# Scattering each expert's results with one indirect transfer that skips empty places

## The edit

The two stores of ScalarE are gone. GpSimd issues one indirect transfer per expert over the 128 half rows of `yo` (2 KB each), behind the gather of a later expert; places without a token carry an index out of bounds and are skipped. The indices are made in the routing stage by two small matmuls and a few VectorE operations. The blanking in the scan covers all 48 blocks instead of the 16 of the overflow: 24 transfers of 512 KB instead of 8.

```diff
--- before.py
+++ after.py
@@ -1664,7 +1664,7 @@
                 conv.states_may_come(sp)
                 sp.dma_start(sst[:, :, :], io["ssm_state"]).then_inc(s["sload"], 16)
                 sp.wait_ge(s["zeroed"], 1)
-                for i in range(NE * CAP, NBLK * CAP, P):
+                for i in range(0, NBLK * CAP, P):
                     sp.dma_start(k.y_rows[i:i + P, :].rearrange("p (c f) -> p c f", c=4),
                                  zeros[:, :].unsqueeze(1).to_broadcast([P, 4, 256])).then_inc(s["stored"], 16)
                 for g in range(2):
@@ -1678,7 +1678,7 @@
                     if b == NB - 3:
                         sp.wait_ge(s["y"], N)
                         out_ahead.load(sp)
-                sp.wait_ge(s["stored"], 16 * (1 + NB - out_ahead.KEPT + OVB * CAP // P))
+                sp.wait_ge(s["stored"], 16 * (1 + NB - out_ahead.KEPT + NBLK * CAP // P))
                 sp.wait_ge(conv.x_loaded, 16)
                 sp.wait_ge(conv.stored, 16)
 
@@ -2622,6 +2622,7 @@
         self.layer = layer
         self.tok = k.sb(f"route{layer}_tok", [CAP, NBLK], I32, ctx=ctx)
         self.slot = k.sb(f"route{layer}_slot", [P, 2, TT], I32, ctx=ctx)
+        self.half_row = k.sb(f"route{layer}_half_row", [P, NE], I32, ctx=ctx)
         self.weight = k.sb(f"route{layer}_weight", [P, 2, TT], ctx=ctx)
         self.more = k.sb(f"route{layer}_more", [1, 1 + OVB], I32, ctx=ctx)
         self.w = k.sb(f"route{layer}_w", [P, KT, 36], ctx=ctx)
@@ -2638,7 +2639,7 @@
     nc, io = k.nc, k.io
     nm = f"rt{layer}_"
     names = ("iota", "tr", "trc", "lt", "ltc", "lg", "e_in", "e_out", "mask", "rank", "pair", "slots",
-             "own_d", "own_p", "done", "mats", "tok")
+             "own_d", "own_p", "done", "mats", "tok", "sums", "twice")
     s = {n: k.sem(nm + n) for n in names}
     stored = [k.sem(f"{nm}stored{i}") for i in range(TT)]
     with ExitStack() as ctx:
@@ -2654,6 +2655,8 @@
         block_id = sb("block_id", [P, NBLK])
         row_id = sb("row_id", [P, CAP])
         tok_id = sb("tok_id", [P, TT])
+        half_id = sb("half_id", [P, NE])
+        sums = sb("sums", [CAP, NE])
         full = sb("full", [P, MAXQ])
         valid = sb("valid", [P, TT])
         t1, t2, t3, t4 = (sb(f"t{i}", [P, TT, 1]) for i in range(4))
@@ -2694,11 +2697,13 @@
                 own.did(nc.gpsimd.iota(expert[:, :], [[1, NE]], base=0, channel_multiplier=0, **kw))
                 own.did(nc.gpsimd.iota(block_id[:, :], [[1, NBLK]], base=0, channel_multiplier=0, **kw))
                 own.did(nc.gpsimd.iota(row_id[:, :], [[1, CAP]], base=0, channel_multiplier=0, **kw))
+                own.did(nc.gpsimd.iota(half_id[:, :], [[2 * CAP, NE]], base=0, channel_multiplier=2, **kw))
                 own.did(nc.gpsimd.iota(tok_id[:, :], [[P, TT]], base=0, channel_multiplier=1, **kw))
                 own.did(nc.gpsimd.iota(full[:, :], [[CAP, MAXQ]], base=CAP, channel_multiplier=0, **kw))
                 own.step(nc.gpsimd.memset(valid[:, :], 1.0))
                 own.step(nc.gpsimd.affine_select(out=valid[:, :], in_=valid[:, :], pattern=[[-P, TT]], base=T - 1,
                                                  channel_multiplier=-1, compare_op=ALU.is_ge, fill=0.0))
+                own.step(nc.gpsimd.tensor_scalar(half_id[CAP:P, :], half_id[CAP:P, :], float(1 - 2 * CAP), None, ALU.add))
                 own.step(nc.gpsimd.tensor_scalar(tok_id[:, :], tok_id[:, :], -BIG, None, ALU.add))
                 pool.sem_inc(s["iota"], 1)
                 for i in range(TT):
@@ -2766,6 +2771,11 @@
                         last = nc.tensor.matmul(sl_ps[:, :], row_hot[0:m, i, t, :], blk_hot[0:m, i, t, :],
                                                 start=(i == 0 and t == 0), stop=(i == 1 and t == TT - 1))
                 last.then_inc(s["slots"], 1)
+                pe.wait_ge(s["sums"], 1)
+                for h in range(2):
+                    last = nc.tensor.matmul(sl_bank[h * CAP:(h + 1) * CAP, 2 * CAP:2 * CAP + NE], k.ident[0:CAP, 0:CAP],
+                                            sums[:, :], start=True, stop=True, skip_group_check=True)
+                last.then_inc(s["twice"], 1)
 
             @block.scalar
             def _(act):
@@ -2915,6 +2925,7 @@
 
 
                 V.tensor_scalar(r.tok[:, :], sl_ps[:, :], BIG, None, ALU.add).then_inc(s["tok"], 1)
+                V.tensor_copy(sums[:, :], sl_ps[:, 0:NE]).then_inc(s["sums"], 1)
 
                 step(V.tensor_reduce(t1[:, :, :], g4[:, :, :], AX_X, ALU.max))
                 step(V.tensor_reduce(t2[:, :, :], g4[:, :, :], AX_X, ALU.add))
@@ -2925,6 +2936,10 @@
                 step(V.tensor_tensor(t2[:, :, :], t2[:, :, :], g_top[:, :, :], ALU.mult))
                 for i in range(2):
                     own.did(V.tensor_tensor(r.weight[:, i, :], top[i][:, :, 0], t2[:, :, 0], ALU.mult))
+                dve.wait_ge(s["twice"], 1)
+                empty = x32[:, 0, :]
+                step(V.tensor_scalar(empty, sl_bank[:, 2 * CAP:2 * CAP + NE], -0.5, BIG, ALU.is_gt, ALU.mult))
+                step(V.tensor_tensor(r.half_row[:, :], empty, half_id[:, :], ALU.add))
                 step(V.tensor_tensor(cmp_o[:, :, :], block_id[0:1, 0:OVB].unsqueeze(2).to_broadcast([1, OVB, NE]),
                                      ovs[0:1, :].unsqueeze(1).to_broadcast([1, OVB, NE]), ALU.is_ge))
                 step(V.tensor_reduce(more_f[:, 1:1 + OVB].unsqueeze(2), cmp_o[:, :, :], AX_X, ALU.add))
@@ -3029,9 +3044,24 @@
                 slots.load(sp)
 
         def pool_main(pool):
+            def scatter(n):
+                p = n % 2
+                pool.wait_ge(done["yo"], n + 1)
+                nc.gpsimd.indirect_dma_start(out=halves, out_offset=bass.IndirectOffsetOnAxis(
+                                                 ap=r.half_row[:, n:n + 1], axis=0),
+                                             in_=yo[p][:, :], in_offset=None,
+                                             bounds_check=2 * NBLK * CAP - 1, oob_is_err=False).then_inc(put[p], 16)
+
+            halves = k.y_rows.rearrange("r (h d) -> (r h) d", h=2)
             for n in range(2, NE):
                 pool.wait_ge(done["tr"], n - 1)
                 ex.gather(r, n)
+                if n >= 4:
+                    scatter(n - 4)
+            for n in range(NE - 4, NE):
+                scatter(n)
+            for p in range(2):
+                pool.wait_ge(put[p], 16 * (NE // 2))
 
         def tensor_main(pe):
             def turn_tokens(n):
@@ -3109,12 +3139,8 @@
                 p = n % 2
                 act.wait_ge(done["y"], n + 1)
                 if n >= 2:
-                    act.wait_ge(put[p], 32 * (n // 2))
+                    act.wait_ge(put[p], 16 * (n // 2))
                 nc.scalar.activation(yo[p][:, :], y_ps[p][:, :], ACT.Copy).then_inc(done["yo"], 1)
-                act.wait_ge(done["yo"], n + 1)
-                for c in range(2):
-                    act.dma_start(k.y_rows[n * CAP:(n + 1) * CAP, c * 512:(c + 1) * 512], yo[p][64 * c:64 * c + 64, :])\
-                       .then_inc(put[p], 16)
 
             for n in range(NE):
                 act.wait_ge(done["gu"], n + 1)
@@ -3125,7 +3151,7 @@
                     keep_result(n - 1)
             keep_result(NE - 1)
             for p in range(2):
-                act.wait_ge(put[p], 32 * (NE // 2))
+                act.wait_ge(put[p], 16 * (NE // 2))
 
         def block_programs(pass_name, rounds, first, load_slot, w_ready):
 
```

## The program it belongs to

```python
def hier_moe(h, w_group, b_group, w_router, b_router, w_gate, w_up, w_down):
    ...
    g_idx = jnp.argmax(g_prob, axis=-1)
    g_top = jnp.max(g_prob, axis=-1)
    ...
    top_p, top_i = lax.top_k(jax.nn.softmax(e_sel, axis=-1), TOP_K)
    wts = top_p / jnp.sum(top_p, axis=-1, keepdims=True) * g_top[:, None]
    expert_id = g_idx[:, None] * EXPERTS_PER_GROUP + top_i
    gates = jnp.einsum('tk,tke->te', wts, jax.nn.one_hot(expert_id, N_EXPERTS, dtype=f32))
    hg = jnp.einsum('td,edf->tef', t, w_gate)
    hu = jnp.einsum('td,edf->tef', t, w_up)
    hid = jax.nn.silu(hg) * hu * gates[:, :, None].astype(hg.dtype)
    out = jnp.einsum('tef,efd->td', hid, w_down)
```

## Where the time went without the edit

| | before |
|---|---|
| median of 3 runs | 1704.09 us (1703.58 to 1708.01) |
| profiled execution: its time, its span | 1704.01 us, 1702.3 us |
| granted TensorE clock, mean | 0.910 |
| busy share: PE, DVE, ACT, POOL | 84%, 37%, 26%, 13% |
| DMA moved, mean rate | 399.71 MB, 235 GB/s |
| weights of experts, issue to landing, median | 24 to 27 us |
| stores `y_rows<-ex_yo`, x128, 128 KB each | landing 2.3 / 7.1 / 9.5 us (min, median, max) |
| gathers `ex_hg<-h_rows`, x64 | landing 6.7 / 7.4 / 9.0 us |
| blanking `y_rows<-ss_zeros`, x8, 512 KB each | issued 561.3 to 578.1 us, landing 9.0 us |

### Its profile

How to read it: one execution, slowest core, us unless ns; L and a number is a source line. 1 busy time by engine, 2 the same in 40 slices (tenths; PEclk the granted TensorE clock), 3 DMA queues, 4 the chain that set the end, 5 groups by cost and what they waited for, 6 DMA issues and landing times. The chain is left out here.

```text
span 1702.3 us, 24936 instructions
## 1 busy us (share of the span) xinstructions
PE 1432.5 (84%) x10119; PEld 1050.7 (62%) x10119; DVE 635.6 (37%) x1220; ACT 448.2 (26%) x745; POOL 217.9 (13%) x354
## 2 busy tenths in 40 slices
PE   4999899988889788898499988739999849998873
PEld 1999744465679433897365544439999735554433
DVE  2422256653236666832511111153255451111115
ACT  2221255522234632421211101142224221111012
POOL 0000023310012433000111101050000011111004
PEclk8999999999999878898699999959999869999995
DMA  7122496769931503222999999931322299999984
GB/s 304 53 97 75 170 370 260 293 249 353 344 130 50 203 1 119 92 100 80 406 383 383 373 386 400 368 107 53 97 87 91 102 407 387 382 388 395 387 308 158
DMA packets 133591, 399.71 MB, mean 235 GB/s; under 512 B 15842, under 2 KB 67682, under 8 KB 110690
## 3 DMA queue, kind: packets, MB, share of 16 engines
q1 hardware_dynamic: 114370, 359.01, 55.9%
q10 hardware_dynamic: 11488, 21.24, 3.4%
q0 software_dynamic: 7616, 17.84, 3.4%
HBM read 368.72 MB, written 37.19 MB: 238 GB/s over the span
## 5 line engine op out<-in xcount | busy, mean ns | idle before, releaser
L3054 PE MATMUL ex_gups<-ex_gu,ex_he 128*64 128x256 f32 x1536 | 184.6, 395 | 32.8 <-DMA ex_gu<-in_moe_w_up 29.8
L3054 PEld LDWEIGHTS ex_gups<-ex_gu,ex_he 128*64 128x64 f32 x1536 | 111.3, 142 | 91.7 <-DMA ex_gu<-in_moe_w_up 33.4
L3099 DVE TENSOR_TENSOR ex_hid<-ex_sg,ex_gups 128x128 f32<-128x128 f32 x64 | 18.4, 287 | 291.1 <-ACT ex_sg L3123 291.1
L3072 PE MATMUL ex_yps<-ex_dn,ex_hid_t 128*64 128x512 f32 x512 | 123.9, 604 | 0.9 <-issue 0.9
L2963 POOL DMA_INDIRECT ex_hg<-h_rows,route_tok x64 | 60.2, 941 | 422.2 <-PE ex_trps L3044 413.3
L225 PE MATMUL sc_ps<-h_hi,sc_hi 128*128 128x272 f32 x352 | 101.7, 289 | 0.5 <-PEq L3296 0.5
L225 PE MATMUL sc_ps<-hT_r,sc_hi 128*128 128x272 f32 x352 | 100.9, 287 | 0.0
L225 PE MATMUL sc_ps<-h_hi,sc_w_r 128*128 128x272 f32 x352 | 100.7, 286 | 0.0
L3123 ACT ACTIVATE ex_sg<-ex_gups 128x128 f32<-128x128 f32 x64 | 17.7, 277 | 273.9 <-PE ex_gups L3054 273.9
L3113 ACT ACTIVATE ex_yo<-ex_yps 128x512 f32<-128x512 f32 x64 | 38.2, 597 | 184.8 <-PE ex_yps L3072 184.8
L3092 DVE COPY ex_he<-ex_trps 128x512 f32<-128x512 f32 x64 | 44.2, 691 | 64.9 <-PE ex_trps L3044 64.9
(11 more groups left out here) (539 smaller groups left out, 3352.6 us busy)
## 6 DMA issues: line engine op xcount, KB each, us to landing
ex_dn<-in_moe_w_down SPq DMA_DIRECT2D x64, 1024.0 KB, 26.5
ex_gu<-in_moe_w_gate SPq DMA_DIRECT2D x48, 1024.0 KB, 25.1
ex_gu<-in_moe_w_up SPq DMA_DIRECT2D x48, 1024.0 KB, 26.8
ada_rest_w<-in_ada_w SPq DMA_DIRECT2D x40, 1024.0 KB, 6.6
as_pages<-in_cache_kT SPq DMA_DIRECT2D x32, 512.0 KB, 6.3
as_pages<-in_cache_v SPq DMA_DIRECT2D x32, 512.0 KB, 5.5
y_rows<-ex_yo ACTq DMA_DIRECT2D x128, 128.0 KB, 7.1
qkv_w<-in_mix_w_in SPq DMA_DIRECT2D x12, 1024.0 KB, 5.1
```

Source lines behind the costliest of these rows:

```text
L3054: last = nc.tensor.matmul(gu_ps[64 * q:64 * q + 64, :, :], he[n % 2][:, j, :], ex.gu[n % G][:, :, j, q * P:(q + 1) * P], start=(j == 0), s ...
L3072: last = nc.tensor.matmul(y_ps[n % 2][64 * c:64 * c + 64, :], hid_t[:, m * CAP:(m + 1) * CAP], ex.dn[n % S][:, m, c * 512:(c + 1) * 512], ...
L3099: nc.vector.tensor_tensor(hid[:, :], sg[:, :], gu_ps[:, 1, :], ALU.mult).then_inc(done["hid"], 1)
```

## Forecast, written ahead of the run

The prediction took the 16 DMA engines to be full in both experts stages (share 1.02), with room for TensorE to follow. From 1704 us it took 7 gained and 3 lost at the ends: 1700 us, between 1691 and 1709.

## On the chip

Slower: a run takes 0.53% more time than it did.

The changed kernel takes 1712.12 us (median of 10 runs, 1707.5 to 1720.58), the kernel before 1701.71 us (median of 10 runs, 1697.87 to 1708.01). The medians lie 10.4 us apart; the ratio to the kernel before, over all these runs, is 1.0053, 95% interval 1.0038 to 1.0069: slower by some 9 us (6.5 to 11.7). The profiled execution of the changed kernel took 1720.58 us, at the upper end; its first 560 us, which the change doesn't touch, are already 3.0 us longer than in the profile before. So stretches are compared here, not whole spans.

The account below looks back on a forecast made before the run.

Parts of the forecast that it names:

- a gain of 7 us in the experts stages: Both experts stages: lighter stores on full DMA engines save 3 to 6 us a layer, 7 in all as likeliest.
- the loss at the end: End of each experts stage: a GpSimd issue of about 1.0 us and slower landing; 1.5 us a layer, 3 in all.
- The forecast's own terms: Experts stage, per layer: stores removed 23 us, filled half rows added 11.5, skipped places 4 to 7; gain put at 3 to 6.
- Skipped places: Scatters in the experts stages: 1,920 empty packets at 35 to 55 ns each, 4 to 7 us a layer.
- the proviso of the forecast: Experts stages: the likeliest gain, 7 us in all, holds provided filled places spread evenly over the engines.
- The larger blanking: Scan: the added transfers fall into idle queues, share 0.00 from 600 to 640 us, and cost nothing.
- The index work: Making the scatter's indices runs while the first gathers land and costs nothing.
- The strongest way to the slower side: Experts stages: half the engines stay as loaded, scatters delay gathers and the end; 1710 us, slower given 0.24 overall.

## Afterwards

### Why the prediction was wrong

The forecast was 1700 us, 4 us faster, out of a gain of 7 us in the experts stages and a loss of 3 us at their ends. The kernel became 9 us slower, and its 1712.12 us lie outside the range of 1691 to 1709 us.

**The main cause: GpSimd became the last engine of the experts stage, and its drain at the stage's end came into the open.** At the end of a stage each engine drains before the barrier. The drains of the other four engines took under 0.1 us there; GpSimd's took 5.19 and 5.21 us in the two layers, though its last transfer had already landed. In the kernel before, GpSimd issued its last gather 33 and 35 us before the stage ended, and its drains of 7.6 and 8.4 us ran beside the last experts. With the scatters it has to wait for the very last result, and only then drains. From the last copy of a result to the combine's first gather the changed kernel took 11.2 and 11.4 us, the kernel before 6.2 and 5.3 us: 11.1 us lost in the two layers together. One explicit drain of GpSimd behind the scatter of expert 28, with every scatter kept, left 0.36 us for the last drain and brought the ratio to the kernel before from 1.0053 down to 0.9998, some 9 us. With the last four experts' results stored by ScalarE instead it was 0.9987.

**The step that failed** is the loss at the end, put at 1.5 us a layer: a GpSimd issue of about 1.0 us, and a slower landing. 5.0 and 6.1 us were lost there, nearly all of it GpSimd's drain of 5.2 us. What the step did count wasn't too low: with the drain out of the way the end took 6.4 and 6.1 us, 0.1 and 0.8 us more than before. The step counted what the transfer needs and put nothing for what the engine does behind it before it may leave the stage. It was there to be read: in the timeline before, the combine's first gather stands behind 34.54 us of idle time of GpSimd, ended by the line that closes the stage. The prediction quoted this row and asked nothing about that line; its view lists the drain, with 7562 and 8362 ns in the two layers.

**Of the gain more was freed than forecast, and less of it arrived.** The forecast's own terms, 23 us for the stores less 11.5 for the filled half rows less 4 to 7 for the skipped places, leave 4.5 to 7.5 us a layer and not the 3 to 6 that it put. Skipped places were priced at 35 to 55 ns each, what was left when a gathered row was put at 170 to 190 ns; in the records of single packets of the kernel before, a gathered row took 217 and 212 ns on average in the two layers. In the changed kernel skipped places stand as packets of 8 bytes, two places each, at 9 ns on average, and the filled half rows as packets of 4,096 bytes, two each. Over the weight stream of a layer the stores had 21.5 to 21.8 us of all 16 engines (q10 27.0 and 27.2 us before, 5.5 after), the scatters have 10.7 and 11.5 us (q0 15.7 and 15.3 before, 26.4 and 26.7 after): 10.8 and 10.3 us freed, where 3 to 6 were forecast.

The Trainium skill's page "DMA: Bandwidth & Descriptors", in its section "SWDGE vs HWDGE vs iDMA", says that a packet of a GpSimd transfer holds preferably at most 4,096 bytes and at most 64 descriptors; the packets of 4,096 bytes with two half rows agree.

But the experts stages became only 3.1 and 1.2 us shorter, 4.3 us in all instead of 7. Two things took up most of the rest. The first is that the weights' packets took longer, 42.2 to 42.3 ns per KB before and 42.9 to 43.1 after, which for the bytes of a layer is 4.6 and 4.1 us. The slower packets stand in all three kernels with scatters, with the early drain and with the last four stored by ScalarE too (42.8 to 43.1 ns per KB), and not with the larger blanking alone (42.3 and 42.1). Why they do was not tried and stays open.

The second is that the landings of a weight load spread apart. Each load reports its landing in 16 parts, and for the last eight loads of down weights in a layer the first and the last part lay 9.7 to 10.8 us apart (medians) in the two kernels without scatters and 15.8 to 18.2 us in the three with them; for the first eight it was 1.6 to 2.9 us in all five. At the end of the stream not all engines were busy while weights were still landing: in the 20 us before the last had landed the DMA share was 0.92 and 0.63 in the two layers, where it had been 1.01 and 0.86. By estimate that leaves 1.8 and 4.6 us of all engines unused, more in the second layer, which kept less of the gain. The two other kernels with scatters show the same (0.92 to 0.93 and 0.60 to 0.62), the larger blanking alone doesn't (1.01 and 0.85). So the proviso of the forecast, filled places that spread evenly over the engines, seems to have failed in part. Which engine moved which packet the records don't tell, and no run placed the tokens otherwise, so that the filled places are the reason isn't shown.

**The sum** by these stretches is 11.1 - 4.3 = 6.8 us slower; the timed 9 us have an interval of 6.5 to 11.7 us.

**The larger blanking costs nothing**, as forecast: alone in the kernel before it gave a ratio of 0.9998 (0.9976 to 1.0019) and a scan of 119.5 us beside 119.8. The index work in the routing stage was expected to hide behind the first gathers. From the write of the gathers' indices to the first matmul on gathered rows it took 11.1 and 11.9 us in the changed kernel and 10.8 and 11.0 before; in the two other kernels with the index work it was 10.3 to 11.5 us, so what it cost, at most some tenths of a us, isn't told apart from nothing.

**The strongest way to the slower side** was put as filled places that fall on half of the engines, and gathers delayed behind the scatters, for 1710 us. The time came out close to that by another way, the drain: the gathers landed after 7.3 us (median) instead of 7.4, and the experts stages became shorter, not longer. An uneven load on the engines, as far as the spread landings tell, took a part of the gain and not all of it.

### What to carry to other kernels

Before work is moved to another engine, ask when that engine will then reach the end of its stage, and what it does there: an engine that was idle at the end hides its drain, and one that closes the stage lays it on the critical path (here 5.2 us a layer). Read the line that closes the stage in the trace, engine by engine, not only the lines that compute. Where GpSimd must issue the last transfer, a drain of its own a few transfers earlier takes the long part out of the end, or another engine takes over the last stores.

### What the runs showed of the hardware

GpSimd's drain grows with the indirect transfers that it has issued since its last one, even when all of them have landed 1.2 us or more before it starts. With 3 since then it took 0.36 us, with 10 it took 0.91 us and with 62 (30 gathers, 32 scatters) 5.2 us; a line through these is about 0.1 us and 0.08 us for each, an estimate. Whether the transfers or the places in them count, these three don't tell apart. Where a transfer is still under way the drain covers its landing too: 8.4 us behind a gather that landed 8.0 us after its issue. It then ended 1.3 us after the last landing with 30 transfers since the drain before (both layers of the kernel before), and 2.4 us after it with 58 or 59 (with the last four stored by ScalarE, and with the early drain). What it does in that time no view here shows.

The Trainium skill's page "Perfetto Trace Analysis", section "DMA Instruction — SWDGE (GPSIMD)", says that the end which the profiler gives to a transfer issued by GpSimd is the end of making its descriptors, and not that of moving the data. The trace agrees that this end is not the landing: the last scatter stands with 0.98 us and landed 3.2 us after its start.

The landing of all scatters, changed kernel:

```profile
L3050 POOL DMA_INDIRECT y_rows<-ex_yo,route_half_row x64: 977/1012/1040, 870.4 to 1667.6; - x64
...
DMA to landing us min/median/max: 2.3/7.3/9.1
```

They landed as the stores had (2.3 / 7.1 / 9.5 us): beside the stream of weights a scatter by GpSimd landed about as soon as a plain store by ScalarE.
